# A first FFN product in a seven-product block form

### What does this kernel compute?

```
f = swiglu(rmsnorm(h, ffn1_pre_w), ffn1_w1, ffn1_w2)      # gate, up = split(x @ w1); (silu(gate) * up) @ w2
h = h + 0.5 * rmsnorm(f, ffn1_post_w)
m = token_mixer(rmsnorm(h, mix_pre_w), ...)               # latent attention and retention, gated, @ w_out
h = h + rmsnorm(m, mix_post_w)
f = swiglu(rmsnorm(h, ffn2_pre_w), ffn2_w1, ffn2_w2)
h = h + 0.5 * rmsnorm(f, ffn2_post_w)
```

### What was edited?

Six of the 22 pairs keep their form. For the other 16, the pair is taken as a matrix of 2 x 2 blocks (gate and up columns, first and second half of the 1024 inputs) and the input as one of 2 x 2 blocks (first and second half of the inputs, first and second half of the tokens). Their product is computed by seven block products in place of eight (Winograd's form). GpSimd makes four sums of weight blocks for each pair, and four sums of the input blocks once. The input is normalised first, so that no factor is applied behind these products. Each block product runs over 4 chunks with 256 tokens and the same three terms. Partial sums that go into several results are copied within PSUM by ScalarE (`seed`), and TensorE adds the next products on top. The weights of these pairs come as pairs of 512 KB loads in four stages, and are split nine block products ahead. The split of the activations (`a_hi`, `a_lo`) no longer stands beside the first product but at the start of the second, whose first two output tiles now go side by side. The residual `x` is loaded a second time, because its place is used.

```diff
...
-W1_UNITS, W2_UNITS = 2 * NJ, len(PART) * KD
+PLAIN = 6
+W1_UNITS, W2_UNITS = 2 * PLAIN, len(PART) * KD
...
+FAST = range(PLAIN, NJ)
+STEPS = [("p1", PLAIN), ("p5", PLAIN)]
+for _j in FAST:
+    _next = [_j + 1] if _j + 1 < NJ else []
+    STEPS += [("p6", _j), ("p2", _j), *(("p1", _n) for _n in _next), ("p7", _j),
+              *(("p5", _n) for _n in _next), ("p3", _j), ("p4", _j)]
+STEP = {name: i for i, name in enumerate(STEPS)}
+LEFT = {"p1": "a11", "p2": "a12", "p3": "s4", "p4": "a22", "p5": "s1", "p6": "s2", "p7": "s3"}
+RIGHT = {"p1": "b11", "p2": "b21", "p3": "b22", "p4": "t4", "p5": "t1", "p6": "t2", "p7": "t3"}
+MOVING = ["b11", "t1", "b21", "b22", "t2", "t3", "t4"]
+SUMS = [name for name in STEPS if LEFT[name[0]][0] == "s"]
+SUM_AT_STEP = {name: i for i, name in enumerate(SUMS)}
+WSLOTS, STAGES, LEAD = 12, 4, 9
...
+    def weight_sum(e, p, j):
+        i = STEP[p, j]
+        slot_free(e, i)
+        dst = wsum[i % WSLOTS][:]
+        for half in {"p5": (0,), "p6": (1,), "p7": (0, 1), "p3": (1,)}[p]:
+            landed(e, j, half)
+        if p == "p5":
+            ins = e.tensor_tensor(dst, block_of("a21", j)[0], block_of("a22", j)[0], ALU.add)
+        elif p == "p6":
+            summed(e, "p5", j)
+            ins = e.tensor_tensor(dst, wsum[STEP["p5", j] % WSLOTS][:], block_of("a11", j)[0], ALU.subtract)
+        elif p == "p7":
+            ins = e.tensor_tensor(dst, block_of("a11", j)[0], block_of("a21", j)[0], ALU.subtract)
+        else:
+            summed(e, "p6", j)
+            ins = e.tensor_tensor(dst, block_of("a12", j)[0], wsum[STEP["p6", j] % WSLOTS][:], ALU.subtract)
+        ins.then_inc(S["s_ready"], 1)
+    def weight_hi(e, i):
+        p, j = STEPS[i]
+        slot_free(e, i)
+        if (p, j) in SUM_AT_STEP:
+            summed(e, p, j)
+            src = wsum[i % WSLOTS][:]
+        else:
+            src, half = block_of(LEFT[p], j)
+            landed(e, j, half)
+        e.activation(swhi[i % WSLOTS][:], src, ACT.Copy).then_inc(S["combo_hi"], 1)
+    def weight_lo(e, i):
+        p, j = STEPS[i]
+        e.wait_ge(S["combo_hi"], i + 1)
+        src = wsum[i % WSLOTS][:] if (p, j) in SUM_AT_STEP else block_of(LEFT[p], j)[0]
+        if p == "p5":
+            summed(e, "p6", j)
+        if p == "p6":
+            summed(e, "p3", j)
+        e.tensor_tensor(swlo[i % WSLOTS][:], src, swhi[i % WSLOTS][:].bitcast(F32),
+                        ALU.subtract).then_inc(S["combo_lo"], 1)
...
+    def moving_sum(e, name):
+        e.wait_ge(S["xn_ready"], KH if name == "t1" else KD)
+        if name == "t1":
+            ins = e.tensor_tensor(xcf["t1"][:], normal_half("b12"), normal_half("b11"), ALU.subtract)
+        elif name == "t2":
+            e.wait_ge(S["t_ready"], 1)
+            ins = e.tensor_tensor(xcf["t2"][:], normal_half("b22"), xcf["t1"][:], ALU.subtract)
+        elif name == "t3":
+            ins = e.tensor_tensor(xcf["t3"][:], normal_half("b22"), normal_half("b12"), ALU.subtract)
+        else:
+            e.wait_ge(S["t_ready"], 2)
+            ins = e.tensor_tensor(xcf["t4"][:], normal_half("b21"), xcf["t2"][:], ALU.subtract)
+        ins.then_inc(S["t_ready"], 1)
+    def moving_hi(e, name):
+        if name[0] == "b":
+            e.wait_ge(S["xn_ready"], KH if name == "b11" else KD)
+        else:
+            e.wait_ge(S["t_ready"], int(name[1]))
+        src = normal_half(name) if name[0] == "b" else xcf[name][:]
+        e.activation(xch[name][:], src, ACT.Copy).then_inc(S["xch_ready"], 1)
+    def moving_lo(e, name):
+        e.wait_ge(S["xch_ready"], MOVING.index(name) + 1)
+        if name in ("t1", "t2"):
+            e.wait_ge(S["t_ready"], {"t1": 2, "t2": 4}[name])
+        src = normal_half(name) if name[0] == "b" else xcf[name][:]
+        e.tensor_tensor(xcl[name][:], src, xch[name][:].bitcast(F32), ALU.subtract).then_inc(S["xcl_ready"], 1)
+    def region(p, j):
+        bank, half = {"p1": (6 + j % 2, 0), "p2": (6 + j % 2, 0), "p6": (j % 2, 1), "p7": (j % 2, 1),
+                      "p3": (j % 2, 0), "p4": (2, 0), "p5": (3, 0)}[p]
+        return psum[:, bank, HALVES[half]]
...
+            for j in FAST:
+                q = j - PLAIN
+                if q >= STAGES:
+                    sp.wait_ge(S["combo_lo"], STEP["p4", j - STAGES] + 1)
+                elif q == 1 or q == 2:
+                    sp.wait_ge(S["lo_ready"], W1_UNITS - RING + 2 * q)
+                elif q == 3:
+                    sp.wait_ge(S["unit_used"], W1_UNITS)
+                for half in range(2):
+                    sp.dma_start(stage[q % STAGES][half][:], wfast[q, :, half]).then_inc(
+                        S[f"stage{q % STAGES}{half}_landed"], 16)
...
+            def product(p, j):
+                i = STEP[p, j]
+                pe.wait_ge(S["combo_lo"], i + 1)
+                pe.wait_ge(S["xcl_ready"], MOVING.index(RIGHT[p]) + 1)
+                if p == "p1":
+                    pair_before(pe, "gate1_ready", j)
+                elif p == "p5":
+                    pe.wait_ge(S["a_ready"], PLAIN)
+                    pair_before(pe, "p5_kept", j, 1)
+                elif p in ("p6", "p2"):
+                    pe.wait_ge(S["seed_p6"], j - PLAIN + 1)
+                elif p == "p7":
+                    pe.wait_ge(S["seed_p3"], j - PLAIN + 1)
+                else:
+                    pe.wait_ge(S["seed_p4"], j - PLAIN + 1)
+                slot = i % WSLOTS
+                for k in range(KH):
+                    w = slice(P * k, P * k + P)
+                    mm = s3(pe, swhi[slot][:, w], swlo[slot][:, w], xch[RIGHT[p]][:, k, :], xcl[RIGHT[p]][:, k, :],
+                            region(p, j), k == 0 and p in ("p1", "p5"), k == KH - 1)
+                mm.then_inc(S["combo_used"], 1)
+            for p, j in STEPS:
+                product(p, j)
             nb = W1_UNITS
-            for m in range(KD - 1):
-                if m >= 2:
-                    pe.wait_ge(S["sq_ready"], SQ0[POST1] + m - 1)
+            for part, tiles_in in enumerate(PART):
+                for k in range(tiles_in):
+                    j = PART0[part] + k
+                    pe.wait_ge(S["al_ready"], j + 1)
+                    for m in range(2):
+                        n0 = nb + 2 * part + m
+                        if k == 0:
+                            pe.wait_ge(S["lo_ready"], n0 + 1)
+                        hi, lo = tile(n0, k)
+                        mm = s3(pe, hi, lo, ah[:, j, :], al[:, j, :], psum[:, F_BANK[m], :], j == 0, j == NJ - 1)
+                        if k == tiles_in - 1:
...
+            def seed(sem, p, j, dst):
+                step_done(act, p, j)
+                act.activation(region(dst, j), region(p, j), ACT.Copy).then_inc(S[sem], 1)
+            def a_hi(j):
+                if j < 4:
+                    act.wait_ge(S["combo_lo"], STEP["p4", NJ - STAGES] + 1)
+                elif j >= 6:
+                    act.wait_ge(S["combo_used"], last_step((j - 6) // 2) + 1 if j < 10 else len(STEPS))
+                if j < PLAIN:
+                    act.wait_ge(S["a_ready"], j + 1)
+                else:
+                    act.wait_ge(S["low_ready"], j - PLAIN + 1)
+                    act.wait_ge(S["high_ready"], j - PLAIN + 1)
+                act.activation(ah[:, j, :], act1[:, j, :], ACT.Copy).then_inc(S["ah_ready"], 1)
...
+            for i, (p, j) in enumerate(STEPS):
+                if p == "p1":
+                    if j - PLAIN < 2:
+                        act.wait_ge(S["gs_ready"], j - 1)
+                    pair_before(act, "sum_ready", j)
+                    seed("seed_p6", "p1", j, "p6")
+                elif p == "p6":
+                    seed("seed_p3", "p6", j, "p3")
+                elif p == "p5":
+                    step_done(act, p, j)
+                    act.wait_ge(S["col_ready"], PRE1 + 1)
+                    pair_before(act, "sum_ready", j)
+                    act.activation(acc[:, HALVES[j % 2]], region("p5", j), ACT.Copy).then_inc(S["p5_kept"], 1)
+                elif p == "p7":
+                    if j == PLAIN:
+                        act.wait_ge(S["a_ready"], PLAIN)
+                    pair_before(act, "low_ready", j, 1)
+                    seed("seed_p4", "p7", j, "p4")
+                elif p == "p2":
+                    step_done(act, p, j)
+                    if j - PLAIN < 2:
+                        act.wait_ge(S["sgr_ready"], PLAIN)
+                    pair_before(act, "low_ready", j)
+                    act.activation(sq[j % 2][:, HALVES[0]], region("p2", j), ACT.Silu).then_inc(S["gate1_ready"], 1)
+                elif p == "p3":
+                    act.wait_ge(S["sum_ready"], j - PLAIN + 1)
+                    pair_before(act, "high_ready", j)
+                    act.activation(sq[j % 2][:, HALVES[1]], av[j % 2][:, HALVES[0]], ACT.Silu).then_inc(S["gate2_ready"], 1)
+                if i + LEAD < len(STEPS):
+                    weight_hi(act, i + LEAD)
```

(178 more changed lines are left out.)

123 lines of the change are left out of this document (95 added, 28 removed).

### Where does the old version spend its time?

How to read it: one execution, slowest core, us unless ns; L and a number is a source line. 1 busy time by engine, 2 the same in 40 slices (tenths; PEclk the granted TensorE clock), 3 DMA queues, 4 the chain that set the end, 5 groups by cost and what they waited for, 6 DMA issues and landing times.

```text
span 591.6 us, 6828 instructions; the slowest of 8 cores (584.8 to 591.6 us)
## 1 busy us (share of the span) xinstructions
PE 564.4 (95%) x2801; PEld 424.5 (72%) x2801; DVE 247.7 (42%) x351; ACT 188.9 (32%) x292; POOL 82.2 (14%) x56
## 2 busy tenths in 40 slices
PE   8899999999999999999999999889999999999665
PEld 8688888888888888888888889887756566533211
DVE  3755443443344334422656522894860354200001
ACT  4753332233233223322222223465440255110010
POOL 0022111121121121110000000476330200000000
PEclk9999999999999999999999999999999999999999
DMA  8835223323322332333142432794899999999994
GB/s 195 232 116 166 78 102 107 98 80 106 107 82 96 106 106 76 105 107 107 71 140 75 121 98 68 179 329 151 260 317 270 337 326 292 341 315 316 299 348 185
DMA packets 22783, 103.69 MB, mean 175 GB/s; under 512 B 2656, under 2 KB 3040, under 8 KB 16992
## 3 DMA queue, kind: packets, MB, share of 16 engines
q1 hardware_dynamic: 22752, 103.25, 55.4%
HBM read 102.98 MB, written 0.26 MB: 175 GB/s over the span
## 4 chain that ended last, share of the span: by engine, by line
PE 78%; DVE 9%; DMA 8%; ACT 2%; SPq 2%; issue 1%; DVEq 0%; ACTq 0%
PE psum L263 22%; PE psum L265 21%; PE psum L264 21%; DMA wring<-w_own 6%; PE psum L912 5%; PE psum L684 3%; DMA raw<-w_ffn 2%; PE psum L839 2%; DVE xl L455 2%; DVE hres L1228 2%; SPq L478 1%; DVE av L1274 1%; DVE fo L1222 1%; PE psum L930 1%; PE psum L821 1%
## 5 line engine op out<-in xcount | busy, mean ns | idle before, releaser
L263 PE MATMUL psum<-xh,whi 128*128 128x512 f32 (+1 forms) x416 | 159.8, 384 | 4.5 <-DVE xl L455 3.0
L264 PE MATMUL psum<-xl,whi 128*128 128x512 f32 (+1 forms) x416 | 157.5, 379 | 0.0
L265 PE MATMUL psum<-xh,wlo 128*128 128x512 f32 (+1 forms) x416 | 157.5, 379 | 0.0
L322 ACT ACTIVATE whi<-raw 128x1024 fp32r<-128x1024 f32 x77 | 81.4, 1059 | 201.7 <-PE psum L265 201.1
L328 DVE TENSOR_TENSOR wlo<-raw,whi 128x1024 fp32r<-128x1024 f32 x67 | 81.9, 1224 | 54.1 <-ACT whi L322 53.9
L263 PEld LDWEIGHTS psum<-xh,whi 128*128 128x128 f32 x416 | 78.9, 190 | 21.1 <-DVE xl L455 4.6
L265 PEld LDWEIGHTS psum<-xh,wlo 128*128 128x128 f32 x416 | 79.0, 190 | 14.4
L264 PEld LDWEIGHTS psum<-xl,whi 128*128 128x128 f32 x416 | 78.9, 190 | 14.4 <-issue 0.2
L263 PE MATMUL psum<-ah,whi 128*128 128x512 f32 (+1 forms) x198 | 73.3, 370 | 0.0
L265 PE MATMUL psum<-ah,wlo 128*128 128x512 f32 (+1 forms) x198 | 72.7, 367 | 0.0
L264 PE MATMUL psum<-al,whi 128*128 128x512 f32 (+1 forms) x198 | 72.1, 364 | 0.0
(11 more groups left out here) (212 smaller groups left out, 499.2 us busy)
## 6 DMA issues: line engine op xcount, KB each, us to landing
wring<-w_own SPq DMA_DIRECT2D x45, 1024.0 KB, 16.9
raw<-w_ffn SPq DMA_DIRECT2D x66, 512.0 KB, 3.4
wring<-w_own SPq DMA_DIRECT2D x8, 768.0 KB, 19.2
raw<-w_kv SPq DMA_DIRECT2D x11, 512.0 KB, 3.4
wring<-w_own SPq DMA_DIRECT2D x4, 640.0 KB, 8.6
hres<-x_t SPq DMA_DIRECT2D x8, 256.0 KB, 8.0
wring<-w_own SPq DMA_DIRECT2D x3, 512.0 KB, 28.2
raw<-w_ffn SPq DMA_DIRECT2D x4, 256.0 KB, 8.0
```

What stands on the lines that cost most here:

```text
L263: e.matmul(dst, lhs_hi, rhs_hi, start=start, stop=False, skip_group_check=True)
L264: e.matmul(dst, lhs_hi, rhs_lo, start=False, stop=False, skip_group_check=True)
L265: return e.matmul(dst, lhs_lo, rhs_hi, start=False, stop=stop, skip_group_check=True)
L322: e.activation(whi[n0 % RING][:], raw[n0 % RING][:], ACT.Copy).then_inc(S["hi_ready"], 1)
```

### How fast was the old version?

| What | Value |
| --- | --- |
| time, median of 3 runs | 622.3 us (595.53, 664.23, 622.3) |
| the profiled execution, its own time | 593.34 us |
| its span on the slowest core (all cores 584.8 to 591.6) | 591.6 us |
| busy, share of the span: PE, PEld, DVE, ACT, POOL | 95%, 72%, 42%, 32%, 14% |
| 100 to 150 us, busy of 50 us: PE, DVE, ACT, POOL | 50.00, 20.26, 14.23, 7.90 us |
| granted TensorE clock from 50 to 340 us, each stretch of 50 us | 1.00 |
| share of the chain that ended last: the three lines of `s3` | 22%, 21%, 21% |

### What was expected?

TensorE was taken as the limit of the first product, busy without a gap from 50 to 340 us. 593.3 - 16 (shorter pairs) + 2 (start and handover) = about 579 us; range 573 to 591.

### Faster or slower?

New time over old: 0.9906, so faster.

| What | Before | After |
| --- | --- | --- |
| time of the runs compared | 594.65 and 595.53 us | 589.25, 589.5 and 589.66 us |
| ratio, 95% interval | | 0.9906, 0.9877 to 0.9934 |
| the profiled execution, its span | 593.34, 591.6 us | 589.5, 587.7 us |
| busy share: PE, PEld, DVE, ACT, POOL | 95, 72, 42, 32, 14% | 94, 75, 54, 42, 27% |
| PE share of the chain that ended last | 78% | 70% |

The kernel became 5.6 us faster, 0.9% (3.9 to 7.3 us by the interval), where 14 were forecast. (Runs in which a die was granted a lower TensorE clock, 622.3 and 664.23 us before and 627.49 us after, are not compared, and in the experiments, where nearly every run had such a die, the cores 0 to 3, the first die, stand for the chip.)

The account below looks back on a forecast made before the run.

Parts of the forecast that it names:

- 16 us less TensorE time in 16 pairs: First product: 16 x (10.88 - 9.88) = 16 us go, all of it on TensorE's path.
- 2 us for the start of the block form: Entry to the block products in the first product: 2 us allowed for their start and the handover.
- faster by over 2%: Whole kernel: the outcome given chance 0.62, beside 0.29 for within 2% and 0.09 for slower.
- a pair becomes 84 products 0.1176 us apart: First product, TensorE: 84 products of 256 columns replace 48 of 512, so a pair takes 9.88 us, not 10.88.
- the side engines hide in the steady part: First product, added per pair: ScalarE 6.7 us, VectorE 6.3, GpSimd 7.2, all under 9.88 us, so they should hide.
- The PSUM copies: First product: copies between blocks have one to four blocks of slack, 1.4 us each.
- The forecast for the second product: Second product: casting and splitting activations costs 0.69 us per tile against 1.37 us of TensorE work, so hidden.
- so they should hide: First product: side engines' added work stays under 9.88 us per pair, with weights split nine blocks ahead.
- the strongest way to slower: First product: four PSUM handovers per pair open some 0.5 us, in-order ScalarE adds 32 us, near 610 us; slower 0.09.

### Why was the prediction wrong, and where it held?

The forecast was 579 us from 593.3: 16 us less TensorE time in 16 pairs, and 2 us for the start of the block form. Measured: 589.5, inside the range of 573 to 591, but "faster by over 2%" had 0.62 and did not come; 5.6 us were gained in place of 14.

- That a pair becomes 84 products 0.1176 us apart, 9.88 us in place of 10.88, was right: 14 pairs of the steady part take 9.88 us each. An eighth of the columns is worth only 9% of the time, because a product of 256 columns takes a little over half of one of 512.
- That the side engines hide in the steady part was right: TensorE has no wait from 89.4 to 245 us, though VectorE's seven splits took 5.8 us a pair where 4.8 were forecast. The PSUM copies hide too, but for 0.6 us in the last pair, where no next pair stands between. The forecast for the second product held: TensorE is without a gap from 250 to 360 us.
- **The step that failed is the 2 us "for the start of the block form and the handover". It was 10.5 us, and this is the main cause of the outcome**: a hole of 7.3 us after the first block product, 2.4 us for 24 products behind it at the 1.2 GHz level, and 0.8 us at the end of the form. 16 less 10.5 is 5.5, and 5.6 us were measured; that the two agree so closely is partly chance, since the interval of the measurement is 3.9 to 7.3 us, and the two profiled executions differ by 5.7 us at the end of the second product and by 3.9 at their ends.
- Behind it stood a comparison of sums: each engine's work per pair is under 9.88 us, and the weights are split nine blocks ahead, "so they should hide". This holds once the nine blocks are made. At the entry they must be made beside the input blocks. The second block product waited for the activation of the last of the six pairs that keep their form, and VectorE's first operation for it (the gate times the RMS factor) stood in its queue behind weight blocks that waited for four GpSimd sums: its operand was ready at about 75.3 us, it was served at 85.84.
- The sums were also added engine by engine, as if VectorE and GpSimd ran side by side. The trace shows them taking turns: a VectorE split of 128x1024 took 3.43 us during a GpSimd sum and 1.21 us without. With the four input sums moved from GpSimd to VectorE, VectorE had more to do and served the gate 3.0 us sooner. The traces also have the exception: an operation with its other input in PSUM took 0.68 us in the midst of a GpSimd sum. The Trainium skill says this on the page "SBUF — State Buffer", section "Who interferes with whom": a VectorE instruction with two inputs in SBUF contends with a GpSimd instruction that reads SBUF, and with at most one, outside the modes that use two ports, it does not. The traces agree on both.
- It was not the gate's place in the queue alone: with the gate served first, TensorE's one wait (7.1 us, or 5.3 on the chip of these experiments) became 1.5 us at the third block and 2.6 us some 18 us later. With that and the input sums moved, 2.6 us stayed, while VectorE, busy without a gap, needed 17.1 us for 14 weight blocks beside GpSimd's sums. It was not the PSUM copies either: with GpSimd's weight sums left out on top, no wait over 0.6 us was left, eleven weight blocks took 6.7 us, and the block form took 158.9 us where the change on the same chip took 166.4 and 16 x 9.88 are 158.1; the cores 0 to 3 took 577.2 us where the change took 586.3 (medians of all runs).

What the strongest way to slower was to be, 0.5 us for each of four PSUM handovers in every pair, did not come. Still open is how the lateness of the change itself divides between GpSimd's own time for the weight sums and the turns it takes with VectorE. The half clock was tested by filling the hole with 58 idle products: the 24 products behind it then took 3.15 us, beside 5.17 with the hole, but this was on another chip, where the clock was 0.81 to 1.00 and the change was not run, so what filling the hole is worth in the kernel's time stays open.

### What carries over to other kernels?

When work moves to other engines to spare the bottleneck, price the filling of the pipeline as well as its steady rate: count what must be done before the first block, on which queues, and what older work stands behind it there. A queue served in order should not hold the bottleneck's next input behind work that waits for a third engine. Where VectorE operations that read two operands from SBUF run beside GpSimd's, here 1.4 to 1.7 us in place of 0.61, the two engines' times belong in one sum, not in two.

### What did the runs show of the hardware?

VectorE and GpSimd shut each other out for whole operations: the split that began at 63.52 us, while a GpSimd sum ran to 65.86, ended 1.1 us after the sum, about its own length. It goes the other way too: with the input sums on VectorE, a GpSimd operation that otherwise took 1.55 us took 4.95, from 62.10 us on, while VectorE's splits followed each other without a gap to 65.9. Eleven weight blocks took 6.7 us with GpSimd idle, and three took 4.1 us while it made sums.

A hole of 7 us in TensorE's work had a price beyond itself: the granted clock fell to 0.50 (1.2 GHz) within it, and products of 256 columns then came 0.213 us apart in place of 0.118 until 94.5 us. Behind holes of 2.6 to 5.3 us in the experiments a stretch at 0.50 was seen too; with the hole filled by products that nobody reads, the clock was 0.81 or more. The page "TensorE: Matmul & The Clock Gate" of the Trainium skill (section "What's actually happening") tells of the same two levels, 1.2 GHz for an idle engine and 2.4 GHz for a busy one; this trace agrees, with 1.00 before the hole, 0.50 in and behind it, and 1.00 again at 96 us.
